# Sliding-window attention in a two-layer decoder step: the band mask as an additive matrix product, two heads paired by partition half, projections two blocks ahead, sample sequences four at a time

### What does this kernel compute?

```python
def sink_attention(q, k, v, mask, sinks):
    s = jnp.einsum('bnqhgd,bnkhd->bnhgqk', q, k).astype(F32) * (SWA_HEAD_DIM ** -0.5)
    s = jnp.where(mask[None, :, None, None], s, -jnp.inf)
    sink = ...
    p = jax.nn.softmax(jnp.concatenate([s, sink], axis=-1), axis=-1)[..., :-1]
    return jnp.einsum('bnhgqk,bnkhd->bnqhgd', p.astype(v.dtype), v)

def swa_prompt(h, w_in, w_out, q_gain, k_gain, sinks):
    q, k, v = swa_qkv(h, w_in, q_gain, k_gain, jnp.arange(T))    # projection, RMS norm of q and k, rotary
    ...                                                          # blocks of 128 queries against 256 keys
    d = SWA_BLOCK + i - j
    mask = (d >= 0) & (d <= WINDOW) & ((n > 0) | (j >= SWA_BLOCK))
    o = sink_attention(qb, kband, vband, mask, sinks).reshape(B, T, SWA_Q_HEADS * SWA_HEAD_DIM)
    return o @ w_out, k[:, T - L:], v[:, T - L:]
```

### What was edited?

- Band mask: the constant becomes 0 or -1e30, and a second matmul (identity times the mask, spread over four heads) adds it into the same PSUM accumulation ahead of the exponential. The two multiplications per block on VectorE and the two on GpSimd go.
- Heads: a pass `m` takes key heads 2m and 2m+1 on the two partition halves, with 4 query heads each; K is no longer written twice. One exponential covers one key block, so the 4 exponentials of a block stay; a score matmul has 512 columns instead of 256. The output weights are loaded by four DMAs in the new order of heads.
- Norm of q and k: the power of -0.5 on GpSimd becomes Ln and Exp on ScalarE.
- Order: the front of block n+2 is recorded in block n, with two sets of qa and qb (the second set lies where FFN 0 kept its tiles); the transposes of block n+1 come at the start of block n; the transposes of the next norm one block later.
- Samples: their front is recorded in block 8, not after block 15. The 16 sequences go in 4 rounds of 4: one transposing pass, one exponential, one mask and one set of products per round, caches loaded as bf16 by DMA on GpSimd's queue; the accumulators take 2 PSUM banks instead of 4, and the reciprocal becomes Ln and Exp.

The diff, cut to its core (removed lines stand in the kernel above):

```diff
--- before.py
+++ after.py
...
-    bm[:, 0, :] = (kk[:, None] >= kk[None, :])
-    bm[:, 1, :] = (kk[:, None] <= kk[None, :])
+    bm[:, 0, :] = np.where(kk[:, None] >= kk[None, :], 0.0, -1e30)
+    bm[:, 1, :] = np.where(kk[:, None] <= kk[None, :], 0.0, -1e30)
...
-MASK_POOL = (1, 3)
+SFRONT = 8
...
+            if name == "so":
+                parts = []
+                for j in range(4):
+                    m_, hf = j // 2, j % 2
+                    r0 = (8 * m_ + 4 * hf) * HD
+                    parts.append((v[hf * HD:(hf + 1) * HD, 4 * m_:4 * m_ + 4, :],
+                                  src[r0:r0 + 4 * HD, :].rearrange("(g d) n -> d g n", g=4), key if j == 3 else ("W", name, j), ("wso", j)))
...
+        qas = [A("qa1", [20, 64], F32, at=self.foff)]
+        qbs = [A("qb1", [20, 64], F32, at=self.foff + 5120)]
+        qas.insert(0, A("qa0", [20, 64], F32)); qbs.insert(0, A("qb0", [20, 64], F32))
+        sqs = [A(f"sq{i}", [20, 64], BF16) for i in range(1)]
+        tabs = [A(f"tabs{i}", [4, 64], F32) for i in range(1)]
...
-        q_rs = [A(f"q_r{i}", [16, 64], BF16) for i in range(1)]; kdups = [A(f"kdup{i}", [4, 2, 64], BF16) for i in range(2)]
+        q_rs = [A(f"q_r{i}", [8, 2, 64], BF16) for i in range(1)]
+        kds = [A(f"kd{i}", [4, 64], BF16) for i in range(2)]
...
-        vaug = [A(f"vaug{i}", [4, 65], BF16) for i in range(3)]
+        vf = A("vf", [256], F32); vfs = vf
+        vaug = [A(f"vaug{i}", [4, 65], BF16) for i in range(4)]
...
-        kTd = [A(f"kTd{i}", [4, 128], BF16) for i in range(3)]
-        pT = [A(f"pT{i}", [2, 4, 128], BF16) for i in range(2)]
-        o_n = A("o_n", [16, 64], BF16); oT = A("oT", [8, 128], BF16)
+        kTs = [A(f"kT{i}", [2, 128], BF16) for i in range(3)]
+        NPT = 3
+        pT = [A(f"pT{i}", [2, 4, 128], BF16) for i in range(NPT)]
...
-            self.act(sq[0:n, 16:20, :], pk, AF.Square, bk1, [("sq", 1)], scale=HD ** -0.5)
-            self.act(sq[0:n, 0:16, :], pq, AF.Square, bk2, [("sq", 0)], scale=HD ** -0.5)
+            self.act(sq[0:n, 16:20, :], pk, AF.Square, bk1, [(sqk, 1)], scale=HD ** -0.5)
             vdst_ops(self.psf(b1), bk1)
-            for buf, bkey, j in ((qa, "qa", 0), (qb_, "qb_", 1)):
+            self.act(sq[0:n, 0:16, :], pq, AF.Square, bk2, [(sqk, 0)], scale=HD ** -0.5)
+            for buf, bkey, j in ((qa, qak, 0), (qb_, qbk, 1)):
                 self.tt(buf[0:n, 16:20, :], pk, tb_[0:n, 2 + j, :].unsqueeze(1).broadcast_to([n, 4, 64]), ALU.mult, bk1 + [(tbk, 2 + j)], [(bkey, 1)])
                 self.tt(buf[0:n, 0:16, :], pq, tb_[0:n, j, :].unsqueeze(1).broadcast_to([n, 16, 64]), ALU.mult, bk2 + [(tbk, j)], [(bkey, 0)])
-            self.reduce(ss, sq[0:n], ALU.add, [("sq", 0), ("sq", 1)], [sk])
-            self.rsq(rs, ss, n, [sk])
-            al = [("qa", 0), ("qa", 1)]; bl = [("qb_", 0), ("qb_", 1)]
+            self.reduce(ss, sq[0:n], ALU.add, [(sqk, 0), (sqk, 1)], [sk])
+            self.act(rs, ss, AF.Ln, [sk, "epsb"], [sk], bias=self.epsb[0:n, 0:1])
+            self.act(rs, rs, AF.Exp, [sk], [sk], scale=-0.5)
+            al = [(qak, 0), (qak, 1)]; bl = [(qbk, 0), (qbk, 1)]
             self.tt(qa[0:n, :, 0:32], qa[0:n, :, 0:32], qb_[0:n, :, 32:64], ALU.subtract, al + bl, al, eng="pool")
             self.tt(qa[0:n, :, 32:64], qa[0:n, :, 32:64], qb_[0:n, :, 0:32], ALU.add, al + bl, al, eng="pool")
-            self.tt(kd[0:n], qa[0:n, 16:20, :].unsqueeze(2).broadcast_to([n, 4, 2, 64]),
-                    rs[:, 16:20].unsqueeze(2).unsqueeze(3).broadcast_to([n, 4, 2, 64]), ALU.mult, [("qa", 1), sk], [kdk])
-            self.tt(q_r[0:n], qa[0:n, 0:16, :], rs[:, 0:16].unsqueeze(2).broadcast_to([n, 16, 64]), ALU.mult, [("qa", 0), sk], [qrk])
+            self.tt(kd[0:n], qa[0:n, 16:20, :], rs[:, 16:20].unsqueeze(2).broadcast_to([n, 4, 64]), ALU.mult, [(qak, 1), sk], [kdk])
+            for m in range(2):
+                self.tt(q_r[0:n, 4 * m:4 * m + 4, :, :].rearrange("p g h d -> p h g d"),
+                        qa[0:n, 8 * m:8 * m + 8, :].rearrange("p (h g) d -> p h g d", h=2),
+                        rs[:, 8 * m:8 * m + 8].rearrange("p (h g) -> p h g", h=2).unsqueeze(3).broadcast_to([n, 2, 4, 64]),
+                        ALU.mult, [(qak, 0), sk], [(qrk, m)])
...
+            for m in range(2):
+                self.tr(pb[:, m, 0:n], kd[0:n, 2 * m:2 * m + 2, :].rearrange("p a b -> p (a b)"), ident[0:n, 0:n], [kdk, "ident"], tk)
+            self.act(kT, pb[:, 0:2, 0:n], AF.Copy, tk, [kTk])
...
-        def scores(n_, hk_):
...
+        def scores(n_, m):
             qT = qTs[n_ % 2]; qTk = f"qT{n_ % 2}"
-            kbs = ([n_ - 1] if n_ > 0 else []) + [n_]
-            nkb = len(kbs)
-            m0 = 0 if n_ > 0 else 1
-            pt = pT[hk_ % 2]; ptk = f"pT{hk_ % 2}"
-            si, sk_ = self.bank(2)
-            w_ = nkb * 256
-            for kbi, kb_ in enumerate(kbs):
+            out = []
+            for kb_ in ([n_ - 1] if n_ > 0 else []) + [n_]:
+                i = pcnt[0] % NPT
+                pcnt[0] += 1
+                pt, ptk = pT[i], f"pT{i}"
+                si, sk_ = self.bank(2)
+                own = kb_ == n_
                 for hf in range(2):
-                    self.mm(self.psf((si[0], hf))[:, kbi * 256:(kbi + 1) * 256],
-                            kTd[kb_ % 3][hf * 64:(hf + 1) * 64, hk_, :], qT[hf * 64:(hf + 1) * 64, 2 * hk_:2 * hk_ + 2, :],
-                            True, True, [f"kTd{kb_ % 3}", qTk], [sk_[hf]])
-            src = self.psf(si, 2).rearrange("p (h x) -> p h x", h=2)[:, :, 0:w_].rearrange("p h (k x) -> p h k x", k=nkb)
-            dst = pt[:, m0:2, :, :].rearrange("p k (h g) q -> p h k (g q)", h=2)
-            self.act(dst, src, AF.Exp, sk_, [ptk], scale=HD ** -0.5)
-            pv3 = pt[:, m0:2, :, :]
-            self.tt(pv3, pv3, band[:, m0:2, :].unsqueeze(2).broadcast_to([128, nkb, 4, 128]), ALU.mult, [ptk, "band"], [ptk],
-                    eng="pool" if hk_ in MASK_POOL else "dve")
-
-        pvb = [None]
-
-        def pvmm(n_, hk_):
-            kbs = ([n_ - 1] if n_ > 0 else []) + [n_]
-            nkb = len(kbs)
-            m0 = 0 if n_ > 0 else 1
-            pt = pT[hk_ % 2]; ptk = f"pT{hk_ % 2}"
-            if hk_ % 2 == 0:
-                pvb[0] = self.bank(2)
-            pvi, pvk = pvb[0]
-            pv = self.psf((pvi[0], hk_ % 2))[:, 0:260].rearrange("p (a b) -> p a b", a=4)
-            for j in range(4):
-                hf, g_ = j % 2, j // 2
-                for kbi, kb_ in enumerate(kbs):
-                    self.mm(pv[:, j, :], pt[:, m0 + kbi, hf * 2 + g_, :], vaug[kb_ % 3][:, hk_, :],
-                            kbi == 0, kbi == nkb - 1, [ptk, f"vaug{kb_ % 3}"], [pvk[hk_ % 2]])
-            if hk_ % 2 == 1:
-                pr = hk_ // 2
-                pv2 = self.psf(pvi, 2).rearrange("p (b x) -> p b x", b=2)[:, :, 0:260].rearrange("p b (a c) -> p b a c", a=4)
-                d0 = dn[:, 0, pr * 4:pr * 4 + 8] if False else dn[:, pr, 0, :]
-                d1 = dn[:, pr, 1, :]
-                self.tt(d0.rearrange("p (b a) -> p b a", b=2), pv2[:, :, :, 64], esink[:, 8 * pr:8 * pr + 8].rearrange("p (b a) -> p b a", b=2),
-                        ALU.add, pvk + ["esink"], [("dn", pr)])
-                self.recip(d1, d0, [("dn", pr)], [("dn", pr)])
-                self.tt(o_n[:, 8 * pr:8 * pr + 8, :].rearrange("p (b a) d -> p b a d", b=2), pv2[:, :, :, 0:64],
-                        d1.rearrange("p (b a) -> p b a", b=2).unsqueeze(3).broadcast_to([128, 2, 4, 64]), ALU.mult,
-                        pvk + [("dn", pr)], [("o_n", pr)])
+                    self.mm(self.psf((si[0], hf)), kTs[kb_ % 3][hf * 64:(hf + 1) * 64, m, :], qT[hf * 64:(hf + 1) * 64, 4 * m:4 * m + 4, :],
+                            True, False, [f"kT{kb_ % 3}", qTk], [sk_[hf]])
+                for hf in range(2):
+                    self.mm(self.psf((si[0], hf)), ident, band[:, 1 if own else 0, :].unsqueeze(1).broadcast_to([128, 4, 128]), False, True,
+                            ["ident", "band"], [sk_[hf]])
+                self.act(pt.rearrange("p h g q -> p (h g q)"), self.psf(si, 2), AF.Exp, sk_, [ptk], scale=HD ** -0.5)
+                out.append((kb_, pt, ptk))
+            return out
...
+        def pvmm(n_, m, units):
+            pvi, pvk = self.bank(2)
+            o_n, onk = o_ns[0], "o_n0"
+            for hf in range(2):
+                pv = self.psf((pvi[0], hf))[:, 0:260].rearrange("p (a b) -> p a b", a=4)
+                for g in range(4):
+                    for i, (kb_, pt, ptk) in enumerate(units):
+                        self.mm(pv[:, g, :], pt[:, hf, g, :], vaug[kb_ % 4][:, 2 * m + hf, :],
+                                i == 0, i == len(units) - 1, [ptk, f"vaug{kb_ % 4}"], [pvk[hf]])
...
+        frs_ = {0: blk_front(0)}
+        blk_tr(0, frs_.pop(0))
+        frs_[1] = blk_front(1)
         for n_ in range(nblk):
-            if n_ == 0:
-                front_tr(0, front(128, 0, [("HT", 0)], 0, mk_vdst(0), False))
```

(182 more changed lines are left out.)

146 lines of the change are left out of this document (36 added, 110 removed).

### What does the profiler show before the change?

One profiled execution on the slowest core, in us unless ns is written; L12 is line 12 of the kernel. 1 busy time (PEld: TensorE's weight loads), 2 busy tenths in 40 slices (PEclk: granted clock), 3 DMA queues, 4 the chain that ended last, 5 costly groups with the idle time before them and its releaser, 6 DMA issues.

```text
span 2205.3 us, 30674 instructions; the slowest of 8 cores (2197.1 to 2205.3 us)
## 1 busy us (share of the span) xinstructions
PE 1937.1 (88%) x10869; PEld 905.5 (41%) x11062; DVE 1148.0 (52%) x1637; ACT 748.2 (34%) x1224; POOL 387.6 (18%) x518
## 2 busy tenths in 40 slices
PE   4889999999999699999999867776755899999998
PEld 2334444444344244444444424333323344444444
DVE  3677676776677443343344655655541433343344
ACT  3655444444366421111112534444436211111111
POOL 2211101101111100000000165666531000000000
PEclk9999999999999899999999978887775999999999
DMA  9835625624632524442142120000024221303103
GB/s 181 197 120 127 154 86 136 158 102 114 158 104 98 105 51 68 65 58 26 19 63 39 15 43 1 1 1 1 1 48 94 39 26 33 58 3 55 29 12 147
DMA packets 106581, 156.35 MB, mean 71 GB/s; under 512 B 8704, under 2 KB 59392, under 8 KB 106368
## 3 DMA queue, kind: packets, MB, share of 16 engines
q0 software_dynamic: 55648, 57.82, 19.0%
q1 hardware_dynamic: 50784, 96.56, 13.7%
HBM read 167.47 MB, written 48.76 MB: 98 GB/s over the span
## 4 chain that ended last, share of the span: by engine, by line
PE 77%; DVE 6%; POOL 6%; issue 5%; DMA 3%; ACT 3%; SPq 1%; DVEq 0%; ACTq 0%; POOLq 0%
PE PS L698 74%; POOL R L715 5%; DVE R L715 4%; PE PS L702 3%; ACT R L708 2%; DMA R<-w_ret_in 2%; DVE R L725 1%; SPq L199 1%; DMA R<-w_ffn_in 1%; POOL R L719 0%; DMA R<-swa_sinks 0%; DVE R L732 0%; POOL R L199 0%; DVEq L520 0%; ACT L708 0%
## 5 line engine op out<-in xcount | busy, mean ns | idle before, releaser
L698 PE MATMUL PS<-R 128*128 128x512 bf16 (+7 forms) x9521 | 1842.2, 348 | 137.4 <-DVE R L715 48.2
L698 PEld LDWEIGHTS PS<-R 128*128 128x128 bf16 (+3 forms) x9714 | 813.1, 100 | 1101.3 <-issue 322.6
L708 ACT ACTIVATE R<-PS 128x512 bf16<-128x512 f32 (+6 forms) x715 | 422.8, 603 | 1208.8 <-PE PS L698 1050.7
L715 DVE TENSOR_TENSOR R<-R,PS 128x1024 f32<-128x1024 f32 (+4 forms) x512 | 481.0, 946 | 645.7 <-PE PS L698 627.4
L708 ACT ACTIVATE R<-R 128x1024 bf16<-128x1024 f32 (+2 forms) x294 | 296.8, 1021 | 212.9 <-DVE R L715 81.2
L715 POOL TENSOR_TENSOR R<-R 128x1 f32<-128x1 f32 (+8 forms) x287 | 287.1, 1011 | 130.3 <-ACT R L708 57.4
L715 DVE TENSOR_TENSOR R<-PS,R 128x128 bf16<-128x128 f32 (+8 forms) x276 | 179.8, 674 | 145.1 <-PE PS L702 70.7
L702 PE MATMUL PS<-R 128*128 128x128 bf16 (+1 forms) x1348 | 136.8, 242 | 125.3 <-DVE R L715 77.1
L715 DVE TENSOR_TENSOR R<-R 128x512 bf16<-128x512 f32 (+6 forms) x236 | 147.5, 643 | 124.1 <-ACT R L708 62.7
L702 PEld LDWEIGHTS PS<-R 128*128 128x128 bf16 (+1 forms) x1348 | 99.7, 108 | 192.6 <-issue 177.5
L725 DVE SCALAR_TENSOR_TENSOR R<-PS,R 128x512 f32<-128x512 f32 (+2 forms) x228 | 140.1, 637 | 61.7 <-PE PS L698 30.4
(11 more groups left out here) (16 smaller groups left out, 52.1 us busy)
## 6 DMA issues: line engine op xcount, KB each, us to landing
R<-state SPq DMA_DIRECT2D x64, 512.0 KB, 3.6
ss_out<-R SPq DMA_DIRECT2D x64, 512.0 KB, 3.1
R<-w_ffn_in POOLq DMA_DIRECT2D x16, 1024.0 KB, 13.8
R<-xp SPq DMA_DIRECT2D x16, 512.0 KB, 15.5
R<-w_ret_in POOLq DMA_DIRECT2D x8, 1024.0 KB, 12.1
R<-w_ffn_out POOLq DMA_DIRECT2D x8, 1024.0 KB, 12.2
yp<-R SPq DMA_DIRECT2D x16, 512.0 KB, 3.8
R<-w_ffn_in POOLq DMA_DIRECT2D x8, 768.0 KB, 10.8
```

The source lines that it names most:

```text
L698: return self.P.op("pe", lambda e: e.matmul(real(out), lhsT=lhsT, rhs=rhs, start=start, stop=stop), reads, writes, dur=max(0.029, self._fs ...
L708: return self.P.op("act", lambda e: e.activation(out=real(out), in_=real(in_), func=func, **kw), reads, writes, dur=(0.38 if "accum_out" i ...
L715: return self.P.op(eng, lambda e: e.tensor_tensor(out=out, in0=real(in0), in1=real(in1), op=op), reads, writes, dur=self._vd(out, eng))
```

### How fast was the old version?

| what | value |
|---|---|
| time, median of 3 runs | 2207.77 us |
| profiled execution: time, span of the slowest core | 2206.92 us, 2205.3 us |
| spans of the 8 cores | 2197.1 to 2205.3 us |
| granted TensorE clock of the 8 cores, mean | 0.942 to 0.944 |
| TensorE matmul busy (PE) | 1937.1 us, 88% of the span |
| VectorE (DVE) busy | 1148.0 us, 52% |
| ScalarE (ACT) busy | 748.2 us, 34% |
| GpSimd (POOL) busy | 387.6 us, 18% |
| chain that ended last | PE 77%, DVE 6%, POOL 6%, issue 5%, DMA 3%, ACT 3% |

### What was expected?

The prediction took the hand-over between engines, with GpSimd's mask and power on the chain, to bound the attention stage. 2207.8 - 70 (blocks) - 50 (samples) = 2088 us, somewhat lower by the clock: 2085 us, range 2045 to 2130.

### Did it help?

New time over old: 0.9296, so faster.

| | before | after |
|---|---|---|
| time, median | 2206.93 us | 2051.59 us |
| ratio of the times, 95% interval | | 0.9296 [0.9278, 0.9314] |
| span of the profiled core | 2205.3 us (core 6) | 2048.3 us (core 5) |
| granted TensorE clock of the 8 cores | 0.942 to 0.944 | 0.983 to 0.988 |

The change made the kernel 7% faster: 155 us by the times, 157 us by the two spans.

The account below looks back on a forecast made before the run.

Parts of the forecast that it names:

- a gain of 70 us in the blocks of the attention stage: Attention blocks: 17.5 to 18 us each instead of 22.2, a saving of 16 x 4.4 = 70 us.
- 50 in the samples: Samples, late in the attention stage: front hidden and 4 rounds of 4, overlapping FFN 1's first products, save 50 us.
- the hand-over between engines: Attention stage: no engine is full; hand-over bounds it, with GpSimd's mask (2.33 us) and power (3.64 us) on the chain.
- two masks and one power of a block, 8.3 us: Attention blocks: GpSimd work that the change removes from each block's chain, 8.3 us.
- With fronts two blocks ahead TensorE should become the limit: Attention blocks: TensorE becomes the limit with small gaps, at an estimated 17.5 to 18 us a block.
- 17.5 to 18 us a block: Attention stage: estimated length of one block after the change, against 22.2 us before.
- 16.5 of it work of TensorE at the old clock: Attention blocks: TensorE's work per block with the masks added, about 16.5 us at clock 0.77, less at a higher one.
- the forecast's 14.4: Attention blocks before the change: TensorE's own work per block, 38.8/60 x 22.2 = 14.4 us at clock 0.77.
- somewhat lower: Whole kernel: the clock should rise with a fuller TensorE, pulling the time somewhat below the 2088 us sum; no size given.
- The strongest way to the other side: Low clock, blocks still 22.2 us, identity products add 16 x 2.1 = 34 us, cache loads cancel samples' gain: about 2240 us; slower: 0.02.
- The prediction's sum: Whole kernel: 2207.8 us less 70 for the blocks and 50 for the samples, 2088 us.

### Why the prediction held, and where its sum was off

It forecast 2085 us (2045 to 2130) and a gain of 70 us in the blocks of the attention stage and 50 in the samples; measured were 2051.6 us, 77 us from the first block's end to the last's, and 57 behind the last one. The stretch from the first block's end to the last's in the kernels that bear on it, in us:

| kernel | length | TensorE busy | idle | granted clock |
|---|---|---|---|---|
| before | 335.6 | 227.6 | 108.0 | 0.80 |
| after | 258.3 | 229.5 | 28.8 | 0.95 |
| after, masks multiplied and power on GpSimd again | 337.4 | 230.5 | 106.9 | 0.81 |
| after, the power alone on GpSimd again | 315.1 | 248.0 | 67.0 | 0.90 |
| after, the masks alone multiplied again | 298.3 | 225.8 | 72.5 | 0.84 |
| after, fronts one block ahead | 270.9 | 236.4 | 34.5 | 0.95 |
| after, samples late and one at a time | 247.7 | 219.1 | 28.7 | 0.97 |

- **The main cause: every block waited for GpSimd's power and for the multiplication by the mask.** The prediction held that the hand-over between engines, with GpSimd's mask and power on the chain, bounds the stage, and that TensorE becomes the limit without them. This is shown: with the mask as a multiplication again (half of it on GpSimd, half on VectorE) and the power on GpSimd again, all else as changed, the kernel took 2132.1 us, 80 us more, and TensorE's idle time in the blocks was that of the kernel before (106.9 and 108.0 us). The power alone back cost 59 us (2110.9): it stands between a front's products and the transposes of q, and ahead of such transposes TensorE then stood still 17 times between 1290 and 1530 us, 32 us in all (after the change once, 0.3 us). In the blocks that is 3.8 us each, 2.6 of them idle time of TensorE and 1.2 longer busy time at a lower clock; that the sum comes near to the 3.6 us of a power is partly chance. The masks alone cost 34 us (about 2085), by the chain more through VectorE than through GpSimd.
- **What took the power's and the masks' place.** Ln and Exp, 0.26 us each on ScalarE, run beside GpSimd's rotation instead of behind it. The Trainium skill ("ScalarE: Activation LUTs", section "Table sets: the hidden batching unit") says that Ln and Exp share one table set, so that the pair needs one load; the trace agrees, with no table load on ScalarE between those at 1262.0 and 1550.2 us, where the fronts run. The Trainium skill ("GPSIMD Engine Reference", section "Elementwise — side-by-side cycle accounting") also gives GpSimd 1.96 times VectorE's time for an f32 addition of two tensors of 2048 columns; here the bf16 mask of 128x1024 took 2.33 us on GpSimd and 1.03 us on VectorE, 2.3 times.
- **What the prediction took off the chain.** It counted two masks and one power of a block, 8.3 us. By the chain of the kernel before, only one of the block's two masks on GpSimd (2.1 us) stood there with an addition (0.6) and the power (3.6), 6.3 us. The forecast time did not rest on the 8.3 but on what TensorE would need; the block went from 22.4 to 17.2 us.
- **The step that named the wrong part.** "With fronts two blocks ahead TensorE should become the limit": TensorE did become the limit (busy for 229.5 of 258.3 us), but not by the lead. With fronts one block ahead the kernel took about 2060 us, 9 us more, and TensorE was nearly as full (236.4 of 270.9 us). With fronts two blocks ahead but mask and power back, a block was as long as before. By the code, the lead is smaller than its name: the transposes of block n+1 moved to the start of block n, so a front is still followed by its own transposes within about a block, and that is the stretch in which the power counted.
- **The size of the blocks' gain.** 17.5 to 18 us a block was forecast, 16.5 of it work of TensorE at the old clock; measured were 17.2, with the samples' front (11 us in all) among them. TensorE's busy time is 229.5/15 = 15.3 us a block; before, over all blocks, it was 15.2, and the forecast's 14.4 came from one stretch. The granted clock rose from 0.80 to 0.95 with a fuller TensorE, as the prediction said it would, "somewhat lower". Nearly the whole gain of 77 us is idle time of TensorE (108.0 to 28.8 us).
- **The samples: 57 us were near the forecast 50 partly by luck.** The hidden front and the rounds of four were the reasons given; undoing both cost 24 us in all (2075.8), 35 behind the last block, and part of those 35 are waits for cache loads that the kernel before did not have. What else shortened that stretch by 22 us was not isolated: smaller accumulators, caches loaded as bf16 without copies, and a reciprocal of 6.55 us on VectorE, on the chain before, that became two activations all changed there.
- **A term that was missing: some 15 us ahead of the stage.** The kernel before lost them between retention and FFN 0, where ScalarE waited 16.0 us for 16 small loads of the sinks. With that part alone mended, the kernel before took 2189 to 2193 us, 13 us less than the unmended kernel run beside it. The full diff has the loads (16 become 4); the prediction looked only at the stage that uses them.
- **The strongest way to the other side** (clock low, identity products on the chain, cache loads behind FFN 1's weights: 2240 us) came about only in its last part, and at little cost: after the change GpSimd's queue stood for 10.4 us at a weight load of FFN 1, with the last block's rotation and the cache loads behind it, and one wait of 4.3 us for the caches on the chain, 1.5 of it idle time of TensorE. The kernel before has such a wait for FFN 1's weights too (13.8 us on its chain, 12.1 after). The clock was 0.95.

The prediction's sum, 2088 us, lay 36 us above the measured time: by the two profiles 7 us of that are in the blocks, 7 behind the last one, 16 ahead of the stage, and 7 between FFN 0 and the first block's end, of which 6 are lost again with mask and power back. In the blocks mask and power are worth 79 us, the lead 13, and the samples' front costs 11, against 77 measured. If they simply add, nothing is left there for the pairing of the heads and for K written once; neither was undone alone, so that stays not shown.

### What carries over to other kernels?

Count an operation on a slow engine by where it stands, not by that engine's busy share: GpSimd was busy for some 60% of the blocks' time (197 of 336 us) and still set the pace, since an operation of 3.6 us stood in series with the work of each block. A pipeline depth that the code names ("two blocks ahead") should be measured between a producer and its own consumer before it gets credit. With static in-order queues, look also at where small preparations for a later stage are queued: one activation that waited for small loads here held ScalarE for 16.0 us and TensorE for 14.6.

### What did the hardware show that was not expected?

- GpSimd's power took 3.64 us for 20 columns of f32 on 128 partitions and 0.57 us for one column: by these two rows an estimated 0.16 us for each further column. An addition of 640 columns took 1.53 us there.
- The 16 loads of 0.5 KB landed a median of 11.6 us after issue, and one of them held the issuing queue for 8.35 us, while weight loads of 1 MB were under way.
- Between variants of the same stage TensorE's granted clock went with how full TensorE was from the first block's end to the last's: 0.95 to 0.97 at 87 to 89% busy, 0.90 at 79%, 0.84 at 76%, 0.80 and 0.81 at 68%. From one stretch of 60 us to the next it did not: with the masks back, 0.83 with 48.1 us busy and 0.91 with 46.5.
- An operation put back on GpSimd was paid in more than gaps: with the power there again TensorE was idle for 38 us more in the blocks, and busy for 18.5 us more on the same products, at clock 0.90 instead of 0.95. How much of the 18.5 is the clock's is not shown; with fronts one block ahead the busy time was 7 us longer at the same 0.95.
